# First sixteen modulation tiles of a two-part transformer: from VectorE row products to fp32 products on TensorE

### What is the reference?

```python
# first block, layer l, both streams (cut)
mod   = silu(c) @ w_ada[l] + b_ada[l]          # 6 x 1024 values: shift1, scale1, gate1, shift2, ...
h     = rms_norm(x, g_norm1[l]) * (1 + scale1) + shift1
proj  = h @ w_in[l]                            # all branches
# attention branches, merge, w_o, gate1; then norm 2 with shift2, scale2, feed forward, gate2
```

### What does the change do?

The sixteen panels are laid out with the inputs on the partitions, so that a panel is eight stationary 128x128 blocks for TensorE. The condition comes as 16 columns in the small vectors (two streams for each of eight chunks). GpSimd asks for all sixteen panels at once, into tiles that are idle then, and a semaphore counts each group of four. TensorE does a group (four tiles, eight fp32 products of two columns each) after every second chunk of the sum of squares. VectorE adds the bias from PSUM in one instruction; it splits the first two weight panels and inverts the norm ahead of that. The tokens and the first weight panels no longer wait for other loads.

```diff
     with nc.Block() as block:
         @block.sync
         def _(sp):
-            for target, name in ((k.small[:, :], "small"), (k.cond, "cond"), (lams, "lam"),
-                                 (k.basics[:, :, :], "basics")):
+            for target, name in ((k.small[:, :], "small"), (lams, "lam"), (k.basics[:, :, :], "basics")):
                 sp.dma_start(target, k.inp[name]).then_inc(k.prep_loaded.sem, 16)
-
-            sp.wait_ge(*k.prep_loaded(4 * 16))
             sp.dma_start(k.stream[:, :, :], k.inp["tokens"]).then_inc(k.tokens_loaded.sem, 16)
 
         @block.gpsimd
         def _(pool):
-            for n in range(ADA_RING):
-                pool.dma_start(k.ada_ring[:, n, :], k.ada_sources[n]).then_inc(k.ada_landed[n], 16)
+            for n in range(ADA_FIRST):
+                pool.dma_start(k.ada_ring[n], k.ada_sources[n]).then_inc(k.ada_groups[n // ADA_GROUP], 16)
 
         @block.vector
         def _(dve):
...
 
         @block.scalar
         def _(act):
-            act.wait_ge(*k.prep_loaded(4 * 16))
-            act.activation(k.cond, k.cond, ACT.Silu)
+            act.wait_ge(*k.prep_loaded(3 * 16))
+            act.activation(k.vec("cond"), k.vec("cond"), ACT.Silu)
             act.wait_ge(*k.prep_vector(5))
             act.activation(k.scalars[:, 4:8], k.scalars[:, 0:4], ACT.Exp).then_inc(k.prep_scalar.sem, 1)
-    k.ends(prep_loaded=64, prep_vector=12, prep_scalar=1, taps_added=16, hidden_ready=16,
+    k.ends(prep_loaded=48, prep_vector=12, prep_scalar=1, taps_added=16, hidden_ready=16,
            product_stored=16, gate_product=16)
 
 
-def modulation_tile(k, dve, n, ring_at, done, slots):
+def modulation_tile(k, dve, n, done, slots):
 
 
     l, tile = divmod(n, 48)
+    ring_at = n - ADA_FIRST
     dve.wait_ge(k.ada_landed[ring_at % ADA_RING], 16 * (ring_at // ADA_RING + 1))
     for s in range(modulated_streams(n)):
         if done >= slots:
...
         @block.sync
         def _(sp):
             if ada:
-                last = ada - 1
-                sp.wait_ge(k.ada_landed[last % ADA_RING], 16 * (last // ADA_RING + 1))
                 for n in range(RING):
                     k.load_panel(sp, n)
             for panel in range(VALUE_PANELS + TILE_JOBS):
...
                 pe.matmul(swap_bank(q), k.table(f"swap_{table(q)}"), targets[q][:, CTX:T], start=True,
                           stop=True).then_inc(k.rope_swapped.sem, 1)
 
+            def modulate(group):
+                condition = k.vec("cond")
+                pe.wait_ge(k.ada_groups[group], 16 * ADA_GROUP)
+                for n in range(ADA_GROUP * group, ADA_GROUP * group + ADA_GROUP):
+                    for c in range(KT):
+                        last = pe.matmul(k.psum[:, 2, 2 * n:2 * n + 2], k.ada_ring[n][:, c * P:(c + 1) * P],
+                                         condition[:, 2 * c:2 * c + 2], start=(c == 0), stop=(c == KT - 1))
+                last.then_inc(k.modulated.sem, 1)
+
             for n in range(KT):
                 pe.wait_ge(*k.squares_ready(n + 1))
                 for s, (a, b) in enumerate(columns):
                     last = pe.matmul(k.psum[:, s, 0:b - a], k.table("ones"), k.probs[:, n % 2, a:b], start=(n == 0),
                                      stop=(n == KT - 1))
                 last.then_inc(k.squares_summed.sem, 1)
+                if ada and n % 2:
+                    modulate(n // 2)
             for c in range(KT):
                 panel = c // 2
                 pe.wait_ge(*k.low_ready(panel + 1))
...
 
         @block.gpsimd
         def _(pool):
-            if ada:
-                load_modulations(k, pool, 0, ada, ADA_RING)
             for q in ROTATED:
                 i = q - ROPE_KEY
                 pool.wait_ge(*stored(q))
...
                     dve.reciprocal(k.probs[:, 3, a:b], k.probs[:, 2, a:b]).then_inc(k.inverse_ready.sem, 1)
 
             if ada:
-                k.rows_done = 0
-                for n in range(ada):
-                    if n == ada - 4:
-                        invert()
-                    k.rows_done = modulation_tile(k, dve, n, n, k.rows_done, 3)
-                k.rows_done = add_modulation_bias(k, dve, 0, 0, ada, 2, k.rows_done)
-                dve.wait_ge(*k.modulated(k.rows_done))
+                invert()
+                next_low(0)
+                next_low(1)
+                groups = ada // ADA_GROUP
+                dve.wait_ge(*k.modulated(groups))
+                bias = k.vec("b_ada0")[:, 0:ada].unsqueeze(2).to_broadcast([P, ada, 2])
+                products = k.psum[:, 2, 0:2 * ada].rearrange("p (a b) -> p a b", b=2)
+                dve.tensor_tensor(k.mods[:, 0, 0:ada, :], products, bias, ALU.add).then_inc(k.modulated.sem, 1)
+                dve.wait_ge(*k.modulated(groups + 1))
+                k.rows_done = groups + 1
             modulated_gains(k, dve, l, 0)
             if not ada:
                 next_low(0)
...
             dve.wait_ge(*k.inverse_ready(2))
             dve.wait_ge(*k.gains_ready(1))
             scale_chunk(0)
-            if ada:
-                next_low(0)
             for c in range(1, KT):
                 scale_chunk(c)
                 low_chunk(c - 1)
-                if ada and c == 2:
-                    next_low(1)
                 if c == 6:
                     next_low(2)
             low_chunk(KT - 1)
...
     k.tables = scope.sbuf("tables", P, k.inp["tables"].shape[1])
     squares = k.head_squares
     if l == 0:
-        k.ada_ring = latents.rearrange("p a b -> p (a b)").rearrange("p (a b) -> p a b", b=D)
-        k.cond = values.rearrange("p a b -> p (a b)")[:, 0:2 * D].rearrange("p (a b) -> p a b", a=2)
-        k.scratch = keys.rearrange("p a b -> p (a b)")
+        k.ada_ring = [tile.rearrange("p a b -> p (a b)")[:, D * j:D * j + D]
+                      for tile, count in ((latents, 3), (values, 3), (keys, 3), (mixed, 7)) for j in range(count)]
         prepare(k)
     with ExitStack() as ctx:
         take_split_ring(k, Scope(k, ctx), KT * P)
...
 
     for l in range(DEPTH):
         arrays[f"ada_{l}"] = np.ascontiguousarray(a["w_ada"][l].T).reshape(48, P, D)
+        if l == 0:
+            arrays["ada_0"][0:ADA_FIRST] = a["w_ada"][0][:, 0:ADA_FIRST * P].reshape(KT, P, ADA_FIRST, P).transpose(
+                2, 1, 0, 3).reshape(ADA_FIRST, P, D)
+            small.append(("cond", np.stack([column(a["c"][0]), column(a["c_ctx"])], axis=2).reshape(P, 2 * KT)))
         for name in ("b_ada", "g_norm1", "g_norm2", "g_cq", "g_ckv", "g_diff", "b_gate", "conv_b"):
             small.append((f"{name}{l}", column(a[name][l])))
         small.append((f"conv_w{l}", taps(a["conv_w"][l])))
```

More of the change, by code:

```diff
@@ L81 @@
 ADA_RING = 3
+ADA_GROUP = 4
 def modulated_streams(n):
@@ L186, in __init__ @@
         self.block_gated = signal("block_gated")
+        self.ada_groups = [ctx.enter_context(nc.semaphore(f"modulation_group_landed_{s}"))
+                           for s in range(ADA_FIRST // ADA_GROUP)]
         self.ada_landed = [ctx.enter_context(nc.semaphore(f"modulation_panel_landed_{s}")) for s in range(ADA_RING)]
@@ L250, in _ @@
             dve.nop().then_inc(k.gate_product.sem, 16)
-            dve.wait_ge(*k.prep_loaded(4 * 16))
+            dve.wait_ge(*k.prep_loaded(3 * 16))
             for l in range(DEPTH):
@@ L309, in add_modulation_bias, with load_modulations @@
     return done + 1
-def load_modulations(k, pool, first, count, loaded=0):
+def load_modulations(k, pool, count):
     done = 0
[L315 to L318, removed]
+    for n in range(count):
+        if n >= ADA_RING:
+            done += modulated_streams(ADA_FIRST + n - ADA_RING)
             pool.wait_ge(*k.modulated(done))
-        pool.dma_start(k.ada_ring[:, at % ADA_RING, :], k.ada_sources[n]).then_inc(k.ada_landed[at % ADA_RING], 16)
+        pool.dma_start(k.ada_ring[:, n % ADA_RING, :], k.ada_sources[ADA_FIRST + n]).then_inc(
+            k.ada_landed[n % ADA_RING], 16)
 def modulated_gains(k, dve, l, which):
@@ L1181, in _ @@
         if ada:
-            load_modulations(k, pool, ADA_FIRST, ada)
+            load_modulations(k, pool, ada)
     n0 = k.take_panels(count)
@@ L1254, in modulate_until @@
             while tiles < end:
-                modulated = modulation_tile(k, dve, ADA_FIRST + tiles, ADA_FIRST + tiles, modulated, 1)
+                modulated = modulation_tile(k, dve, ADA_FIRST + tiles, modulated, 1)
                 tiles += 1
```

### What did one profiled run look like?

The page is one execution under the profiler, slowest core; times in us unless marked ns, Lnnn a source line. Parts: engine busy times, 40 slices in busy tenths (PEclk is TensorE's granted clock), DMA queues, the critical chain, the costliest instruction groups (busy, mean ns, idle before and its releaser), DMA issues. The chain is left out here.

```text
span 4230.9 us, 54006 instructions
## 1 busy us (share of the span) xinstructions
PE 3890.5 (92%) x19922; PEld 3026.3 (72%) x19922; DVE 2278.4 (54%) x3956; ACT 1587.8 (38%) x2706; POOL 309.2 (7%) x278
## 2 busy tenths in 40 slices
PE   5988979998999898999899899979889998989998
PEld 3875557776888787865666688856578886657886
DVE  6355567854553574365622455255656725565752
ACT  2245561112442453254611344233444424344431
POOL 0000001111000000100000100104010010400001
PEclk8999999999999999999999999989899999979999
DMA  5100005551222343200022233222023222202332
GB/s 179 56 28 19 1 26 175 192 184 55 99 94 101 103 163 106 80 23 19 2 82 87 75 99 100 94 67 70 30 77 97 95 99 82 80 14 86 99 98 81
DMA packets 86729, 350.83 MB, mean 83 GB/s; under 512 B 9520, under 2 KB 9648, under 8 KB 85680
## 3 DMA queue, kind: packets, MB, share of 16 engines
q1 hardware_dynamic: 72752, 298.53, 21.5%
q0 software_dynamic: 13824, 50.34, 3.5%
HBM read 346.73 MB, written 2.10 MB: 82 GB/s over the span
## 5 line engine op out<-in xcount | busy, mean ns | idle before, releaser
L498 DVE TENSOR_TENSOR split_low<-weight_ring,split_high 128x1024 fp32r<-128x1024 f32 (+1 forms) x460 | 610.8, 1328 | 754.4 <-ACT split_high L490 739.7
L490 ACT ACTIVATE split_high<-weight_ring 128x1024 fp32r<-128x1024 f32 (+1 forms) x474 | 524.7, 1109 | 995.8 <-PE banks L1363 468.1
L1535 PE MATMUL banks<-normed_high,split_high 128*128 128x512 f32 (+1 forms) x1760 | 653.5, 371 | 55.2 <-DVE normed_low L437 36.0
L1535 PE MATMUL banks<-normed_low,split_high 128*128 128x512 f32 (+1 forms) x1760 | 651.3, 370 | 0.0
L1535 PE MATMUL banks<-normed_high,split_low 128*128 128x512 f32 (+1 forms) x1760 | 650.5, 370 | 0.0
L1535 PEld LDWEIGHTS banks<-normed_high,split_high 128*128 128x128 f32 x1760 | 334.3, 190 | 117.5 <-issue 61.5
L1535 PEld LDWEIGHTS banks<-normed_high,split_low 128*128 128x128 f32 x1760 | 334.4, 190 | 55.7
L1535 PEld LDWEIGHTS banks<-normed_low,split_high 128*128 128x128 f32 x1760 | 334.4, 190 | 55.4
L1363 PE MATMUL banks<-hidden_high,split_high 128*128 128x512 f32 (+1 forms) x880 | 325.1, 369 | 8.8 <-DVE split_low L498 8.8
L1363 PE MATMUL banks<-hidden_low,split_high 128*128 128x512 f32 (+1 forms) x880 | 324.4, 369 | 0.0
L1363 PE MATMUL banks<-hidden_high,split_low 128*128 128x512 f32 (+1 forms) x880 | 324.3, 369 | 0.0
(11 more groups left out here) (308 smaller groups left out, 6905.0 us busy)
## 6 DMA issues: line engine op xcount, KB each, us to landing
weight_ring<-in_up SPq DMA_DIRECT2D x220, 512.0 KB, 3.5
weight_ring<-in_down SPq DMA_DIRECT2D x80, 704.0 KB, 4.0
modulation_ring<-in_ada POOLq DMA_DIRECT2D x80, 512.0 KB, 4.4
weight_ring<-in_merge SPq DMA_DIRECT2D x48, 768.0 KB, 4.5
weight_ring<-in_inputs SPq DMA_DIRECT2D x36, 512.0 KB, 3.4
weight_ring<-in_out SPq DMA_DIRECT2D x32, 512.0 KB, 3.6
latents<-in_ada POOLq DMA_DIRECT2D x16, 512.0 KB, 4.7
weight_ring<-in_xbc SPq DMA_DIRECT2D x16, 512.0 KB, 3.6
```

The lines of the kernel that those rows point to most:

```text
L490: act.activation(k.splits[0][:, (n0 + panel) % RING, 0:width], k.slot(n0 + panel)[:, 0:width], ACT.Copy).then_inc(k.high_ready.sem, 1)
L498: dve.tensor_tensor(k.splits[1][:, s, 0:width], k.ring[:, s, 0:width], k.splits[0][:, s, 0:width].bitcast(F32), ALU.subtract).then_inc(k.l ...
L1535: last = pe.matmul(sums(r, half), w, x, start=(c + j == 0), stop=(c == KT - 1 and j == 2))
```

### How fast was the old version?

| | before |
|---|---|
| median of 3 runs | 4236.02 us (4231.57 to 4241.05) |
| profiled execution | 4232.92 us |
| its span | 4230.9 us |
| TensorE busy | 3890.5 us (92% of the span) |
| VectorE busy | 2278.4 us (54%) |
| ScalarE busy | 1587.8 us (38%) |
| mean granted TensorE clock | 0.961 |

### Did it help?

Slower: a run takes 0.98% more time than it did.

| | before | after |
|---|---|---|
| median of 4 runs | 4234.51 us (4231.57 to 4241.05) | 4277.94 us (4270.4 to 4279.94) |
| ratio to before, 95% interval | | 1.0098 (1.0085 to 1.0111) |
| span of the profiled execution | 4230.9 us | 4275.3 us |
| mean granted TensorE clock | 0.961 | 0.956 |

What follows compares the result with a forecast made beforehand. It took VectorE's modulation rows to bound the first stage and TensorE the kernel from 70 us. To 4236 us it added 4 for a later first product and 15 for low clock, less a little for earlier tokens: 4250 us, range 4232 to 4270.

Steps and rivals of the forecast that it cites:

- VectorE's modulation rows bound the stage before: First 65 us: VectorE, busy 24.27 of 25.00 us from 35 to 60 us, sets the pace before the change.
- If the tokens land at about the same time, the sums of squares start at 22.6 us as before: First stage: sums from 22.6 us, plus 13.1 and 29.4 us of TensorE work, end the modulations at 65 us.
- A product costs 0.23 us at the full clock: Modulation products on TensorE: the weight load is the price, same for two columns; 128 x 0.23 = 29 us.
- Half of the products run at the lower clock: Modulation products on TensorE: half taken at the 1.2 GHz level, at twice the time, adding 29 / 2 = 15 us.
- The forecast's way to the other side: First stage: clock stays at 2.4 GHz, also for first input-weight products, tokens land some us earlier; 4234 us, not slower.
- The tail from the last modulation to the first product with the input weights: End of first stage: 5.5 us loses a VectorE split and becomes about 4; first product at about 69 us.
- The stages behind are unchanged: After the first stage: no term added; from 70 us TensorE is busy without a gap and sets the pace.
- its own sum of 4255 us: Whole kernel: 4236 + 4 + 15, then a little less for tokens asked for earlier, giving 4250 us.

### Why was the prediction wrong?

It forecast slower, which came, but 4250 us (4232 to 4270) where 4277.94 us was measured: 14 us of loss foreseen, 43.4 us found.

**The main cause.** The loss has two causes of about the same size, and each was taken away by itself. The block that prepares ends only when the panels that GpSimd asked for have landed: with that wait left out the kernel took 4257.62 us. And the products of two columns let TensorE's clock fall to 0.62, for the sums of squares between them as well: with 128 columns in the same products (126 of them not used, the results in four PSUM banks instead of one) it took 4256.2 us. With both edits it took 4239.23 us, beside 4235.49 us for the kernel before, and the first product with the input weights, which ends the stage, started at 64.25 us instead of 102.49 (64.96 before the change). So the two causes are the whole loss of the stage; 3.7 us stay in the later stages, and their cause is open.

**VectorE's modulation rows bound the stage before.** Right: there VectorE was busy for 24.27 of 25.00 us from 35 to 60 us. VectorE did nothing from 10.7 to 87.9 us in the changed kernel, and what bounded the stage in their place was a start at 35.83 us and then TensorE without a gap to 98.5 us.

**If the tokens land at about the same time, the sums of squares start at 22.6 us as before.** This step failed. It took the landing of the tokens for the start of the sums, and the end of the block that prepares had no term. The tokens landed earlier, at 16.9 us (before: 21.7), but the sums began at 35.83 us. The request for thirteen more panels had been moved into the block that prepares, and the end of that block waits for them: the last landed at about 34 us, and SyncE and ScalarE went on at 34.91 and 34.93 us, but at 10.79 and 16.60 us with GpSimd's wait at the end left out. In the kernel before, only three panels were asked for there, VectorE itself worked until 15.7 us, and the wait could not be seen. This term was set at about zero and measured 13.2 us against the start before (35.83 less 22.62), or 18.3 us by the run without the wait (17.50 instead of 35.83).

**A product costs 0.23 us at the full clock, two records of about 0.115 us, 29 us in all.** Right. With 128 columns at a granted clock of 1.00, 64 records took 7.3 us (69.52 to 76.8), 0.114 us each, so 29 us for 256. With two columns, 16 records took 1.7 us (72.32 to 74.02) at a granted clock of 1.00, about as much each. The Trainium skill, "TensorE: Matmul & The Clock Gate", section "LDWEIGHTS (loading the stationary operand)", says that a weight load is paid by its columns. The traces agree as far as they go: all these loads have 128 columns, and the records are about as far apart with 128 moving columns (0.112 us, 48 from 40.34 to 45.70 us) as in the small products of 31 (0.115 us).

**Half of the products run at the lower clock, 15 us more.** Right for the products, by luck, since the half was a guess that no row stood behind: the four groups took 10.4, 11.1, 10.5 and 11.5 us, 43.5 us in all, where 44 had been summed. But the sum gave the low clock to the products alone. The sums of squares stand between the groups and took 5.3, 4.5, 5.2 and 4.2 us, 19.2 us instead of the 13.1 of before. That is the second mis-sized term, 6 us. The forecast's way to the other side, a clock that stays high, came only when 128 columns were moved. The records show TensorE busy for all of 57.40 us at 0.62 with two columns and for all of 36.50 us at 1.00 with 128. The Trainium skill, "TensorE: Matmul & The Clock Gate", section "What's actually happening", says that the clock is set by how busy TensorE has been of late. By their busy shares in the profile the two stretches are alike, so here that share did not tell which clock was granted; the measurement decides.

**The tail from the last modulation to the first product with the input weights shrinks from 5.5 to about 4 us.** Right: 3.98 us. The clock was at 0.50 from 98.5 to 106.4 us, so the first chunk of products with the input weights ran slowly, as it did before the change.

**The stages behind are unchanged.** The forecast assumed it by adding nothing. By the starts of the same ScalarE instructions, the profiled execution came from 37.6 us of delay at 100 us of the time before to 44.4 us at its end. Of these 6.8 us, about 5 arise between 390 and 420 us of the time before, where the clock in attention was granted less (0.66 from 428 to 458 us after the change, 0.89 from 390 to 420 us before). With both edits the same stretch lost 4.9 us, although it started at the old time, and with the wait alone left out also 4.9; with the 128 columns alone it lost 0.3 us. Behind the stage these three lost 7.0, 10.2 and 4.2 us in all. What makes the grant differ there stays open.

The sum of the terms had put the first product with the input weights at 84 us (69 + 15); it came at 102.49. Of these 18.5 us, 13.2 are the late start and 6 the squares at the low clock, less 0.5 for products that came a little cheaper. Behind them come the 6.8 us of the later stages, and about 5 us that the forecast had taken off its own sum of 4255 us for tokens asked for earlier. The tokens did land 4.9 us earlier, and nothing could use them.

### What carries over to other kernels?

Before requests of GpSimd are put into a block, ask whether the block's end can afford to wait until they have landed; an early request is worth nothing if the engines then stand at that end (here 18 us). Before small products go to TensorE, price them by the weight load and at both clock levels, and with them whatever stands between them on that engine. If more moving columns leave the distance of the products at the full clock as it is, wider products can be faster than narrow ones (36.5 instead of 57.4 us here).

### What did the runs show of the hardware?

- 3 MB of tokens landed 14.7 us after their request while eight MB of panels were asked for on the other queue, and 10.2 us after it in the kernel before. They landed earlier (16.9 instead of 21.7 us) because they were asked for 9.4 us earlier. The DMA engines moved about 400 GB/s meanwhile (397 from 12 to 22 us).
- Moving 128 columns instead of 2 through each of 128 fp32 products made the stretch of products and squares 20.9 us shorter (36.50 instead of 57.40), at a granted clock of 1.00 instead of 0.62.
- Within the products of two columns the granted clock went back and forth. The records are about 0.11 us apart just after the squares of two chunks (16 from 72.32 to 74.02 us, clock 1.00 from 72.3 to 74.0) and 0.21 us apart some us later (32 from 60.30 to 67.12 us, clock 0.50 from 60.3 to 67.1).
